# Latent attention's up-projections as three fp32r products

**Trace summary.** One profiled execution on the slowest core, in us unless ns is written; L12 is line 12 of the kernel. 1 busy time (PEld: TensorE's weight loads), 2 busy tenths in 40 slices (PEclk: granted clock), 3 DMA queues, 4 the chain that ended last, 5 costly groups with the idle time before them and its releaser, 6 DMA issues.

```text
span 2558.3 us, 46168 instructions
## 1 busy us (share of the span) xinstructions
PE 2429.6 (95%) x17946; PEld 1976.9 (77%) x17946; DVE 1678.2 (66%) x2767; ACT 1057.3 (41%) x1748; POOL 375.1 (15%) x340
## 2 busy tenths in 40 slices
PE   7999999989898999999999999889999999899987
PEld 4888888857776788888788888779997875577866
DVE  3777787665555787788877754675555325666665
ACT  4222234365344522222522223555455344555354
POOL 2000011023353200000100001001013700120052
PEclk9999999999999999999999999999999999999999
DMA  7655663200000365566455542324563221023301
GB/s 269 232 192 195 194 204 114 89 23 3 3 4 24 118 208 194 192 195 203 165 195 191 193 142 84 101 75 160 184 175 107 91 95 50 1 66 132 124 18 50
DMA packets 88422, 323.35 MB, mean 126 GB/s; under 512 B 9712, under 2 KB 10864, under 8 KB 87504
## 3 DMA queue, kind: packets, MB, share of 16 engines
q1 hardware_dynamic: 86864, 310.68, 37.3%
q0 software_dynamic: 1408, 10.59, 1.1%
HBM read 320.18 MB, written 1.05 MB: 126 GB/s over the span
## 4 chain that ended last, share of the span: by engine, by line
PE 82%; DVE 9%; ACT 3%; issue 3%; DVEq 1%; DMA 1%; POOL 0%; POOLq 0%; ACTq 0%; SPq 0%
PE bank L503 22%; PE bank L504 22%; PE bank L505 22%; PE bank L1397 1%; DVE row_statistics L1451 1%; PE bank L1406 1%; PE bank L2239 1%; DVE weights_hi_lo L409 1%; PE bank L1422 1%; PE bank L2245 1%; DMA weight_ring<-stream_k 1%; PE bank L1824 1%; ACT weights_hi_lo L404 1%; PE bank L2876 1%; DVE work L3226 1%
## 5 line engine op out<-in xcount | busy, mean ns | idle before, releaser
L404 ACT ACTIVATE weights_hi_lo<-weight_ring 128x1024 fp32r<-128x1024 f32 (+1 forms) x379 | 394.7, 1041 | 1082.3 <-PE bank L505 1057.0
L503 PE MATMUL bank<-input_hi,weights_hi_lo 128*128 128x512 f32 (+1 forms) x2032 | 743.0, 366 | 15.9 <-DVE weights_hi_lo L409 9.8
L409 DVE TENSOR_TENSOR weights_hi_lo<-weight_ring,weights_hi_lo 128x1024 fp32r<-128x1024 f32 (+1 forms) x373 | 453.1, 1215 | 436.9 <-ACT weights_hi_lo L404 435.4
L504 PE MATMUL bank<-input_lo,weights_hi_lo 128*128 128x512 f32 (+1 forms) x2032 | 739.4, 364 | 0.0
L505 PE MATMUL bank<-input_hi,weights_hi_lo 128*128 128x512 f32 (+1 forms) x2032 | 739.4, 364 | 0.0
L503 PEld LDWEIGHTS bank<-input_hi,weights_hi_lo 128*128 128x128 f32 x2032 | 385.7, 190 | 82.9 <-issue 19.8
L504 PEld LDWEIGHTS bank<-input_lo,weights_hi_lo 128*128 128x128 f32 x2032 | 385.7, 190 | 60.5 <-issue 0.7
L505 PEld LDWEIGHTS bank<-input_hi,weights_hi_lo 128*128 128x128 f32 x2032 | 385.4, 190 | 59.7
L503 PE MATMUL bank<-hidden_hi_lo,weights_hi_lo 128*128 128x512 f32 (+1 forms) x936 | 335.6, 359 | 1.4 <-DVE hidden_hi_lo L1111 1.1
L504 PE MATMUL bank<-hidden_hi_lo,weights_hi_lo 128*128 128x512 f32 (+1 forms) x936 | 333.6, 356 | 0.0
L505 PE MATMUL bank<-hidden_hi_lo,weights_hi_lo 128*128 128x512 f32 (+1 forms) x936 | 333.6, 356 | 0.0
(11 more groups left out here) (525 smaller groups left out, 2967.1 us busy)
## 6 DMA issues: line engine op xcount, KB each, us to landing
weight_ring<-stream_k SPq DMA_DIRECT2D x498, 512.0 KB, 3.5
weight_ring<-stream_f SPq DMA_DIRECT2D x64, 448.0 KB, 3.4
weight_ring<-stream_f SPq DMA_DIRECT2D x32, 512.0 KB, 3.7
extra_tiles<-condrows POOLq DMA_DIRECT2D x3, 1024.0 KB, 9.1
constants<-consts POOLq DMA_DIRECT2D x1, 2112.5 KB, 9.4
residual_stream<-xin SPq DMA_DIRECT2D x1, 2048.0 KB, 11.3
work<-nabias POOLq DMA_DIRECT2D x1, 2048.0 KB, 9.4
residual_stream<-ctx POOLq DMA_DIRECT2D x1, 1024.0 KB, 6.0
```

What stands on the lines that cost most here:

```text
L404: act.activation(split_place(place)[:, 0, 0:words], w[:, 0:words], ACT.Copy).then_inc(hi_ready, 1)
L409: eng.tensor_tensor(split_place(place)[:, 1, 0:words], ring[:, n % RING, 0:words], split_place(place)[:, 0, 0:words].bitcast(F32), ALU.sub ...
L503: pe.matmul(out, weights[:, 0, w], x_hi, start=first, stop=False)
L504: pe.matmul(out, weights[:, 0, w], x_lo, start=False, stop=False)
```

**Starting point.**

- median of 3 runs: 2563.8 us (2560.21 to 2565.89)
- the profiled execution: time: 2560.08 us
- the profiled execution: span: 2558.3 us
- TensorE matmul busy: 2429.6 us, 95%
- VectorE busy: 1678.2 us, 66%
- ScalarE busy: 1057.3 us, 41%
- GpSimd busy: 375.1 us, 15%
- upper part of a slab, ScalarE (L404), mean: 1041 ns
- lower part of a slab, VectorE (L409), mean: 1215 ns

**Task.**

```python
cq, ckv, k_rope, mq, mk, mv, mo, gates, z = split_cols(u @ w_in, EVEN_SPLITS)
q = to_heads(rmsnorm(cq, q_norm) @ w_uq, MLA_HEADS)
kv = to_heads(rmsnorm(ckv, kv_norm) @ w_ukv, MLA_HEADS)
q_nope, q_rope = q[..., :MLA_NOPE], q[..., MLA_NOPE:]
k_nope, v = kv[..., :MLA_NOPE], kv[..., MLA_NOPE:]
if rotate:
    q_rope = apply_rope2d(q_rope, cos, sin)
    k_rope = apply_rope2d(k_rope, cos, sin)
```

**Modification.** The six slabs of the up-projections and the five rank tiles are each split into an upper and a lower fp32r part, and each fp32 product becomes three fp32r products (`split_product`). ScalarE writes the upper parts of slabs and ranks, GpSimd the lower parts of the slabs, VectorE the lower parts of the ranks. The parts of the slabs alternate between two places in the input's upper-part buffer (`H_HI`), which is free once `l0_in` has ended; the ranks' parts go to `H_LO` and `HID`. The rotation's scratch tiles are reduced from eight to three.

```diff
+    if stage == "mla_up":
+        return 6
...
+UP_PLACES = (-3, -4)
...
+            if place in UP_PLACES:
+                i = 4 * UP_PLACES.index(place)
+                return H_HI[:, i:i + 4, :].rearrange("p (h a) t -> p h (a t)", h=2)
...
+        UP_ORDER = (3, 4, 0, 1, 2)
+        UP_WORDS = (D, D, 6 * P, 6 * P, 6 * P, 6 * P)
+        def rank_hi(i):
+            return H_LO[:, 3 + i, :]
+        def rank_lo(i):
+            return HID[:, i, :]
+        def up_hi(act, n):
+            act.wait_ge(slab_done, UPD + n - 1 if n > 1 else UPD)
+            split_hi(act, UP_PLACES[n % 2], UP0 + n, UP_WORDS[n])
+        def up_lo(pool, n):
+            split_lo(pool, UP_PLACES[n % 2], UP0 + n, SPLIT_AT["mla_up"][0] + n + 1, UP_WORDS[n], first_ready)
+        def mla_ranks_scalar(act, ranks):
+            act.wait_ge(qk_normed, RANKS + 5)
+            for i in ranks:
+                act.activation(rank_hi(i), BIG[:, i, :], ACT.Copy).then_inc(qk_rooted, 1)
+        def mla_ranks_vector(dve, ranks):
+            for i in ranks:
+                dve.wait_ge(qk_rooted, RANKS + 2 + UP_ORDER.index(i) + 1)
+                dve.tensor_tensor(rank_lo(i), BIG[:, i, :], rank_hi(i).bitcast(F32), ALU.subtract).then_inc(qk_normed, 1)
+        def mla_heads_gpsimd(pool):
+            for n in range(2):
+                up_lo(pool, n)
+            spread_positions_gpsimd(pool)
+            for n in range(2, 6):
+                up_lo(pool, n)
         def mla_heads_scalar(act):
+            up_hi(act, 0)
+            mla_ranks_scalar(act, UP_ORDER[:2])
             gates_scalar(act)
+            up_hi(act, 1)
+            mla_ranks_scalar(act, UP_ORDER[2:])
             act.wait_ge(heads_ready, 3)
             for t in range(4):
                 act.activation(WORK[HD:P, 8 + t, :], BIG[HD:P, 29, :], ACT.Copy).then_inc(rope_spread, 1)
-            act.wait_ge(slab_done, UPD + 1)
+            up_hi(act, 2)
             for t in range(4):
...
+                if t == 1:
+                    up_hi(act, 3)
             for h in range(8):
                 act.wait_ge(slab_done, UPD + 2 + h // 2 + 1)
+                if h in (0, 2):
+                    up_hi(act, 4 + h // 2)
...
             for n in range(2):
-                w = take(pe, UP0 + n)
+                pe.wait_ge(first_ready, FIRST_AT["mla_up"][0] + n + 1)
+                pe.wait_ge(qk_normed, RANKS + 7)
...
-                        mm = pe.matmul(pb[4 * n + t][:, :], w[:, (2 * t + i) * P:(2 * t + i + 1) * P], BIG[:, 3 + i, :],
-                                       start=i == 0, stop=i == 1)
+                        mm = split_product(pe, pb[4 * n + t][:, :], UP_PLACES[n], 2 * t + i, rank_hi(3 + i), rank_lo(3 + i),
+                                           i == 0, i == 1)
...
             for n in range(4):
-                w = take(pe, UP0 + 2 + n)
+                pe.wait_ge(first_ready, FIRST_AT["mla_up"][0] + 2 + n + 1)
+                pe.wait_ge(qk_normed, RANKS + 10)
...
         def mla_heads_vector(dve, attention):
             all_copied(dve, 2, 1)
             dve.wait_ge(tables_loaded, 16 * 3)
-            rotate(dve, [(BIG[:, 29, :], pb[6], TAB("cosmk"), TAB("sinmk"))], 1.0, WORK[:, 27:28, :], q_turned, ODD_HEADS)
+            mla_ranks_vector(dve, UP_ORDER[:2])
+            rotate(dve, [(BIG[:, 29, :], pb[6], TAB("cosmk"), TAB("sinmk"))], 1.0, WORK[:, 22:23, :], q_turned, ODD_HEADS)
             dve.drain().then_inc(heads_ready, 1)
+            mla_ranks_vector(dve, UP_ORDER[2:])
             stabiliser_vector(dve)
...
-                x, tmp = WORK[:, h, :], WORK[:, 20 + h, :]
+                x, tmp = WORK[:, h, :], WORK[:, 20 + h % 3, :]
...
-            spread_positions_gpsimd(pool)
+            mla_heads_gpsimd(pool)
```

More of the change, by code:

```diff
@@ L118 @@
 SPLIT_AT, _ = offsets([(stage, n) for stage, (_, n) in DONE_AT.items()
-                       if not stage.startswith(("mods", "mla_up"))])
+                       if not stage.startswith("mods")])
 FIRST_SPLITS = [stage for stage in SPLIT_AT if not stage.startswith("ffn_out")]
 def gpsimd_splits(stage):
+    if stage == "mla_up":
+        return 6
     return 0 if stage.startswith("ffn_out") or stage == "odd_out" else 2 if stage.endswith("_out") else 1
@@ L1522, in attend_scalar @@
                 yield
-        qk_squared, qk_summed, qk_rooted = sem("head_or_rank_squared"), sem("head_or_rank_squares_summed"), sem("head_or_rank_rms_ready")
-        qk_normed, qk_turned = sem("head_or_rank_normed"), sem("head_rotated_half_ready")
+        qk_squared, qk_summed, qk_rooted = sem("head_or_rank_squared"), sem("head_or_rank_squares_summed"), sem("head_or_rank_rms_then_rank_hi_ready")
+        qk_normed, qk_turned = sem("head_or_rank_normed_then_rank_lo_ready"), sem("head_rotated_half_ready")
         values_turned = sem("values_transposed")
@@ L1823, in mla_heads_tensor @@
                     for i in range(3):
-                        mm = pe.matmul(pb[2 * n + j][:, :], w[:, (3 * j + i) * P:(3 * j + i + 1) * P], BIG[:, i, :],
-                                       start=i == 0, stop=i == 2)
+                        mm = split_product(pe, pb[2 * n + j][:, :], UP_PLACES[n % 2], 3 * j + i, rank_hi(i), rank_lo(i),
+                                           i == 0, i == 2)
                 mm.then_inc(slab_done, 1)
```

**Effect.** Change in run time: +0.30%.

| | before | after |
|---|---|---|
| median time | 2563.99 us (20 runs) | 2571.09 us (2564.81 to 2575.85, 20 runs) |
| ratio after to before | | 1.0030, 95% interval 1.0022 to 1.0037 |
| profiled execution: span | 2558.3 us | 2571.3 us |
| mean granted TensorE clock in it | 0.991 | 0.985 |

What follows compares the result with a forecast made beforehand. TensorE was taken to bound the stage, running its 40 fp32 products almost without a gap. Saved products less late start and late value copies, 7.1 - 3.0 - 0.4 = 3.7 us less, gave 2560.1 us, range 2556.5 to 2563.5.

Steps and rivals of the forecast that it cites:

- Forty products save 7.1 us: In the up-projection stage, TensorE's 40 fp32 products at 0.858 us become three fp32r matmuls at 0.68, saving 40 x 0.178 us.
- TensorE starts 3.0 us later: First up-projection, begun at 2106.7 before, waits for the first slab split and two ranks' lower parts, ending at 2109.7.
- Later slabs should be split in time: Slabs after the first: a pair of parts needs about 0.8 + 1.8 us, while a slab takes 4.1 to 5.4.
- The way that was named to a slower kernel: GpSimd's lower halves fall behind; each of the last four slabs waits 2.6 us, 10.4 in all, giving about 2570.5 us.
- The stabiliser (VectorE's scans for the layer's other branch), pushed back some 3.7 us, delays the value copies by perhaps 0.4 us: On VectorE, scans pushed back some 3.7 us delay the value copies ahead of TensorE's transposes by perhaps 0.4 us.
- Nothing behind the stage changes: Work after the up-projection stage was forecast unchanged, so the stage's 3.7 us less was the kernel's whole forecast saving.

**Why the prediction was wrong.**

The prediction was 2560.1 us, 3.7 us less than before, with a range of 2556.5 to 2563.5; the kernel took 2571.09 us, 7.1 us more than before. Below, the stage is the stretch from GpSimd's fetch of the rotation tables, right behind the input projection, to the first rotation behind the last slab of the up-projections; in the profiled executions it took 41.3 us before and 45.2 after.

The main cause: GpSimd's subtractions for the lower parts of the weights hold up VectorE's instructions that read two operands from SBUF (the memory of every tile but TensorE's banks, which are PSUM). Ahead of VectorE's copies of the values out of PSUM three of its instructions met one: a rank part of 0.65 us took 2.67 us, a scan of 1.2 us took 2.8 us and one of 0.7 us took 2.25 us. The value copies, which TensorE's transposes need, stand behind them in VectorE's queue. So TensorE, which before the change had been busy through this stage, stood still for 4.1 us, and ran at about half clock behind that. With GpSimd's six subtractions cut to two columns each and all else left as it was, that wait was gone and the kernel took 2562.34 us in place of 2571.09 us, level with before (ratio 0.9999, 0.9989 to 1.0009).

The Trainium skill, on its page "SBUF — State Buffer", section "Who interferes with whom", states that a VectorE instruction with two SBUF inputs contends with a GpSimd instruction that reads SBUF, and that the order of issue decides who is blocked. The traces agree: the rank part went from 0.65 to 2.67 us, the value copies, whose input is in PSUM, took 2.48 us under a running subtraction and without one, and a subtraction of 768 columns that began 0.1 us behind a scan took 2.73 us where others took 1.8 to 2.1. One meeting is less plain: with the first rank parts moved ahead of VectorE's wait for the tables, a VectorE subtraction of 0.7 us that began 0.24 us ahead of GpSimd's took 2.62 us, with GpSimd's last copy still running when it began.

Point by point:

- *Forty products save 7.1 us.* The forecast set the fp32 products' pace in this stage against that of the fp32r products in the stage ahead. Right at full clock: three fp32r matmuls took 0.68 us in place of the fp32 product's 0.858. With GpSimd's subtractions cut and the lower parts of the first two ranks put ahead of VectorE's wait for the tables, the kernel was faster than before, 2558.74 us (ratio 0.9982, 0.9971 to 0.9993).
- *TensorE starts 3.0 us later.* Right for the start: the first product came 6.06 us behind the fetch of the tables, in place of 2.89, so 3.2 us later. What was left out is the clock: behind the 3.0 us wait it fell to the lower level, and the 16 products of the first two slabs took 12.6 us, from the first one's start to that of the next slab's (2110.02 to 2122.65), in place of 16 x 0.68 = 10.9. A start as late, put alone into the kernel before, cost 2.0 us by the medians (ratio 1.0014, 1.0003 to 1.0024) and 3.5 us in its stage; there the clock stayed at 1.00.
- *Later slabs should be split in time.* Right: TensorE had no wait on GpSimd. The way that was named to a slower kernel, GpSimd falling behind and costing 10.4 us, did not happen; GpSimd's subtractions were in time and harmed another engine. That this way was priced at about 2570.5 us, close to the measured 2571.09, is chance.
- *The stabiliser (VectorE's scans for the layer's other branch), pushed back some 3.7 us, delays the value copies by perhaps 0.4 us.* This is the step that failed. The rows of GpSimd's and VectorE's lower parts were read as durations that each engine has for itself. In the changed kernel the stabiliser ended 24.3 us behind the fetch of the tables in place of 15.2, so it was pushed back 9.2 us; with the subtractions cut it was 4.4 us. TensorE's wait was 4.1 us in place of the forecast 0.4, and at the lower clock the transposes took 3.0 us in place of 1.75 and the slab behind them 4.7 in place of 4.1.

The terms as measured, 3.2 (start) + 1.7 (first slabs at the lower clock) + 4.1 (wait for the values) + 1.9 (transposes and slab at the lower clock) - 7.1, sum to 3.8 us, and the stage grew by 3.8 us. Against the forecast of 3.7 us less, the late start and its clock account for 1.9 us of the miss (0.2 + 1.7), the late value copies and their clock for 5.6 (3.7 + 1.9).

- *Nothing behind the stage changes.* This is not settled. The medians differ by 7.1 us and the stages by 3.8, so 3.3 us lie elsewhere. In the one profiled execution after, the clock fell again in the other branch's work (0.63 on average from 2206 to 2222 us, 1.00 in the same work before). From the last rotations to the end, the profiled executions of the two kernels with fp32 products (the one before, and the same with only a late start) took 413.3 and 416.8 us, those of the four with split products 418.5 to 422.6. But the longest of these, with the subtractions cut and the first rank parts put earlier, is an execution 7.6 us above its kernel's median; it too showed such a fall (0.57 on average from 2198 to 2210 us), though its stage was shorter than before's. That kernel's twelve executions went from 2551.87 us, at a mean granted clock of 0.992, to 2566.46 us, at 0.986. Over the four variants that were run, the difference of medians less that of the stages went from -2.1 to +1.7 us. Whether the change itself brings on later clock falls stays open.

**What to carry to other kernels.**

Work given to an idle GpSimd is not free if VectorE reads two SBUF operands at that time: ask which VectorE instructions will run beside it and who waits behind them, and add up to the whole GpSimd instruction to each that meets one (here 1.5 to 2.0 us, for subtractions of 2.1 to 2.7 us). Handing out work by engines' busy shares (GpSimd 15% here) misses this. Moving a VectorE instruction earlier can gain nothing if it then meets another GpSimd instruction: the lower parts of the first two ranks, put ahead of the wait for the tables, met GpSimd's first subtraction and took 2.96 us in place of 1.29, and the kernel took 2570.68 us.

When the stage's bound engine gets faster, the slack of the engines beside it goes too: the value copies ended 2.6 us ahead of the transposes before the change (2123.0 against 2125.6 us), and with GpSimd's subtractions cut only 0.8 us ahead (2123.9 against 2124.7), so that there was little room for any hold-up.

**What the runs showed of the hardware.**

- GpSimd's copies with one input hold VectorE up far less than its subtractions of two. Beside the four copies of 64x512 (3.65 to 3.67 us together, 2.74 in the kernel before), VectorE's lower parts of the ranks took about 1.1 us each in place of 0.65: both lose a little, and neither stands for the other's whole length.
- After waits of 3.0, 3.1, 2.7 and 3.3 us at the start of the stage the granted clock fell in two kernels (the changed one, 0.53 from 2111 to 2114.5 us, and the one with GpSimd's subtractions cut, 0.66 from 2108 to 2113) and stayed at 1.00 in the other two (the changed one with the first rank parts put ahead of the wait for the tables, and the kernel before with only a late start). The length of the wait alone did not decide it.
